# Modulation sums moved from the first feed-forward to the first projection and the index scores

## The edit

All 48 tiles of `w_ada` are loaded, multiplied and reduced during IN1, with three buffers instead of two: first the 32 of columns 16 to 47, in slabs 1 to 12, then the 16 of columns 0 to 15, four in each of slabs 13 to 16. The first 32 reduced tiles go to DRAM in eight groups of four (256 KB each) and come back into a region of SBUF that is free before the index scores. The sums of columns 0 to 15 run on TensorE after products 14 to 17 of IN1. Of the others, 16 take the place of the 16 filler products, and 16 stand one behind each of the first 16 index scores. FFN1 has no sums any more. The modulation is added in two parts.

```diff
-    ADA = [at(f"ADA{b}", [P, KT_N, P], A_R + 65536 + 8192 + 4096 * b) for b in range(2)]
-    RED = [at(f"RED{b}", [P, P], A_R + 65536 + 16384 + 512 * b) for b in range(2)]
+    ADA = [at(f"ADA{b}", [P, KT_N, P], A_R + 65536 + 4096 * b) for b in range(3)]
+    RED = at("RED", [P, 8, P], A_R + 65536 + 12288)
+    red_spill = nc.dram_tensor("red_spill", [8, P, 4 * P], F32, kind="Internal").ap()
+    ADA_FIRST, ADA_LATER = 16, 32
+    ADA_ORDER = [*range(ADA_FIRST, ADA_FIRST + ADA_LATER), *range(ADA_FIRST)]
+    ADA_OF_SLAB = {1: 2, **{m: 3 for m in range(2, 10)}, 10: 1, 11: 2, 12: 3, **{m: 4 for m in range(13, 17)}}
@@ gpsimd, ahead of the wait for the gating unit in IN1
+        def ada_load(n):
+            pool.dma_start(ADA[n % 3][:, :, :].rearrange("p k n -> p (k n)"), ada[ADA_ORDER[n], :, :]).then_inc(ada_loaded[n % 3], 16)
+        pool.wait_ge(silc_ready, 1)
+        ada_load(0)
+        ada_load(1)
+        for n in range(len(ADA_ORDER)):
+            pool.wait_ge(ada_loaded[n % 3], 16 * (n // 3 + 1))
+            pool.tensor_tensor(ADA[n % 3][:, :, :], ADA[n % 3][:, :, :],
+                               silc[:, :].unsqueeze(2).broadcast_to([P, KT_N, P]), ALU.mult).then_inc(ada_prod, 1)
+            if n:
+                pool.wait_ge(ada_red, n)
+            if n + 2 < len(ADA_ORDER):
+                ada_load(n + 2)
+            if n % 4 == 0 and 4 <= n <= ADA_LATER:
+                group = n // 4 - 1
+                pool.dma_start(red_spill[group, :, :], RED[:, 4 * (group % 2):4 * (group % 2) + 4, :].rearrange("p a n -> p (a n)")
+                               ).then_inc(red_spilled, 16)
@@ gpsimd, in FFN1: the loads and multiplications are gone; ahead of IN2
+        pool.wait_ge(red_spilled, 16 * ADA_LATER // 4)
+        for group in range(ADA_LATER // 4):
+            j, q = group // 2, group % 2 * 2
+            back = (CUQ[:, j, q:q + 2, LEAD_N:] if j < PE_TILES else
+                    CU[:, j, PAD + q * 2 * P:PAD + (q + 2) * 2 * P].rearrange("p (a n) -> p a n", a=2))
+            pool.dma_start(back, red_spill[group, :, :].rearrange("p (a n) -> p a n", a=2)).then_inc(red_back, 16)
@@ tensor, IN1
+        def ada_sum(n, red):
+            pe.matmul(TP[1][:, 1, ADA_ORDER[n]:ADA_ORDER[n] + 1], red, ones[:, 0:1], start=True, stop=True).then_inc(mod_col, 1)
+        def first_ada_sums(m):
+            for n in range(ADA_LATER + 4 * (m - 13), ADA_LATER + 4 * (m - 12)):
+                pe.wait_ge(ada_red, n + 1)
+                ada_sum(n, RED[:, n % 8, :])
         for m in range(13, 17):
             product(IN1 + m, m % 2, m // 2, XH, XL)
+            if m > 13:
+                first_ada_sums(m - 1)
...
         product(IN1 + 17, 1, 8, XH, XL)
+        first_ada_sums(16)
@@ tensor, FFN1
-                    if which == 0 and (up or m % 2):
-                        a = m if up else 8 + (m - 8) // 2
-                        ada_sum(grp, a)
...
-                for m, sums in ((3, (0,)), (4, (1, 2)), (5, (3, 4)), (6, (5, 6))):
-                    product(g0 + m, (g0 + m) % 2, (g0 + m) // 2, XH, XL)
-                    for a in sums:
-                        ada_sum(0, a)
-                group(0, 7)
+                group(0, 3)
@@ tensor, IN2, ahead of and between the index scores
-        idle_products(16, 0)
+        pe.wait_ge(red_back, 16 * ADA_LATER // 4)
+        for n in range(ADA_LATER // 2):
+            ada_sum(n, red_back_tile(n))
...
                 last.then_inc(idx_scores, 1)
+                if n < ADA_LATER // 2:
+                    ada_sum(ADA_LATER // 2 + n, red_back_tile(ADA_LATER // 2 + n))
@@ vector, IN1
+        def ada_reduce(n):
+            dve.wait_ge(ada_prod, n + 1)
+            if n >= ADA_LATER + 8:
+                dve.wait_ge(mod_col, n - 8 - ADA_LATER + 1)
+            elif n >= 8:
+                dve.wait_ge(red_spilled, 16 * ((n - 8) // 4 + 1))
+            dve.tensor_reduce(RED[:, n % 8, :], ADA[n % 3][:, :, :].rearrange("p k n -> p n k"), AX.X, ALU.add).then_inc(ada_red, 1)
+        def modulation(cols, norm_gain, at_scl):
+            seq(dve.tensor_tensor(mod[:, cols], TP[1][:, 1, cols], vec[:, VCOL["b_ada"] + cols.start:VCOL["b_ada"] + cols.stop], ALU.add))
+            dve.scalar_tensor_tensor(out=scl[:, at_scl:at_scl + 8], in0=mod[:, 3 * at_scl + 8:3 * at_scl + 16], scalar=1.0,
+                                     in1=vec[:, VCOL[norm_gain]:VCOL[norm_gain] + 8], op0=ALU.add, op1=ALU.mult).then_inc(mod_ready, 1)
+        ada_next = 0
         for m in range(20):
             if 0 < m < N_IN1 - 1:
                 lo(IN1 + m + 1, (m + 1) % 2)
             if 2 <= m < 10:
                 turned_tile(m - 2)
+            for _ in range(ADA_OF_SLAB.get(m, 0)):
+                ada_reduce(ada_next)
+                ada_next += 1
+            if m == 17:
+                dve.wait_ge(mod_col, ADA_FIRST)
+                modulation(slice(0, ADA_FIRST), "g_mix", 0)
@@ vector, FFN1 (in each product with a sum) and its end
-                        dve.wait_ge(ada_prod, grp * 12 + (a + 1))
-                        dve.wait_ge(mod_col, grp * 12 + (a + 1))
-                        dve.tensor_reduce(RED[a % 2][:, :], ADA[a % 2][:, :, :].rearrange("p k n -> p n k"), AX.X,
-                                          ALU.add).then_inc(ada_red, 1)
@@ vector, behind the index scores
+        dve.wait_ge(mod_col, ADA_FIRST + ADA_LATER)
+        modulation(slice(ADA_FIRST, ADA_FIRST + ADA_LATER), "g_mlp", 8)
```

More of the change, by code:

```diff
@@ L426, in build @@
     usq_ready, u_hi, u_split = sem("usq_ready"), sem("u_hi"), sem("u_split")
-    ada_loaded = [sem(f"ada_loaded{b}") for b in range(2)]
+    ada_loaded = [sem(f"ada_loaded{b}") for b in range(3)]
+    red_spilled, red_back = sem("red_spilled"), sem("red_back")
     ada_prod, ada_red, mod_col, mod_ready = sem("ada_prod"), sem("ada_red"), sem("mod_col"), sem("mod_ready")
@@ L565, in slabs_of, with red_back_tile @@
             body(m, g, g % 2, g // 2)
+    ADA_FIRST, ADA_LATER = 16, 32
+    ADA_ORDER = [*range(ADA_FIRST, ADA_FIRST + ADA_LATER), *range(ADA_FIRST)]
+    ADA_OF_SLAB = {1: 2, **{m: 3 for m in range(2, 10)}, 10: 1, 11: 2, 12: 3, **{m: 4 for m in range(13, 17)}}
+    assert sum(ADA_OF_SLAB.values()) == len(ADA_ORDER) and sum(ADA_OF_SLAB[m] for m in range(1, 13)) == ADA_LATER
+    def red_back_tile(n):
+        j, q, at_q = n // 8, n % 8 // 2, n % 2 * P
+        if j < PE_TILES:
+            return CUQ[:, j, q, LEAD_N + at_q:LEAD_N + at_q + P]
+        return CU[:, j, PAD + n % 8 * P:PAD + (n % 8 + 1) * P]
     N_HF_BEFORE_OUT = 8 * 3 + 4
@@ L845, in _ @@
         pool.dma_start(spill_v, XT[:, :, :]).then_inc(spilled, 16)
[L848 to L863, removed]
         pool.wait_ge(slab_done, 1 + IN2 - 8)
         pool.dma_start(POSI[:, :], positions.broadcast_to([P, S])).then_inc(pos_loaded, 16)
[L866 to L875, removed]
         pool.wait_ge(spilled, 16)
@@ L1680, in turn_values @@
                 pe.wait_ge(turn_out, 8 + 2 * j + par - 1)
+                if j == 0 and par == 1:
+                    pe.wait_ge(mod_ready, 1)
                 for t in range(NT):
@@ L1815, in ffn @@
         def ffn(g0, which, xbase):
[L1816 to L1821, removed]
             def group(grp, m0=0):
@@ L1933, in _ @@
                 pe.wait_ge(psum_free[(g - 1) % 2], (g - 1) // 2 + 2)
+                pe.wait_ge(mod_ready, 2)
                 for t in range(NT):
@@ L2112, in _ @@
         dve.memset(RB[0:33, :], 1.0).then_inc(cleared, 1)
-        for n, s in enumerate((slab_done, psum_free[0], psum_free[1], usq_ready, mod_col, mod_col)):
+        for n, s in enumerate((slab_done, psum_free[0], psum_free[1], usq_ready)):
             dve.memset(keep[:, n:n + 1], 0).then_inc(s, 1)
@@ L2398, in group @@
                         lo(grp * 16 + (g + 1), 1 - b)
-                    if which == 0 and (m < 8 or m % 2):
-                        a = m if m < 8 else 8 + (m - 8) // 2
-                        dve.wait_ge(ada_prod, grp * 12 + (a + 1))
-                        dve.wait_ge(mod_col, grp * 12 + (a + 1))
-                        dve.tensor_reduce(RED[a % 2][:, :], ADA[a % 2][:, :, :].rearrange("p k n -> p n k"), AX.X,
-                                          ALU.add).then_inc(ada_red, 1)
                     if m < 8:
@@ L2449, in _ @@
         ffn(FFN1, 0, lambda k: 1.0)
[L2450 to L2455, removed]
         norm(D, RMS_EPS, KT_N, SQF, SSQF, first=7, between=lambda: lo(IN2 + 1, (IN2 + 1) % 2), last_on_pe=True)
```

## What the kernel has to compute

```python
# second block (the change concerns mod)
cond = silu(c)                                   # (1, 1024)
mod = einsum('bd,de->be', cond, w_ada) + b_ada   # 6144 values = 48 columns of 128
sh1, sc1, gt1, sh2, sc2, gt2 = split(mod, 6)
h = rmsnorm(x, g_mix) * (1 + sc1) + sh1          # needs columns 0 to 15
proj = h @ w_in                                  # q, k, v, qi, ki, wi, cu
logits = einsum('bthd,bsd->bths', qi, ki) * 64 ** -0.5
score = einsum('bth,bths->bts', wi, relu(logits))   # top 256 keys are taken
x = x + gt1 * (mixed @ w_out)                    # columns 16 to 23
h = rmsnorm(x, g_mlp) * (1 + sc2) + sh2          # columns 24 to 39
x = x + gt2 * (relu(h @ w_up) ** 2 @ w_down)     # columns 40 to 47
```

## The kernel as it stood

| what | value |
| --- | --- |
| time, median of 3 runs (lowest to highest) | 2672.82 us (2669.67 to 2678.74) |
| the profiled execution: time, span | 2672.25 us, 2670.3 us |
| busy, share of the span: PE, DVE, ACT, POOL | 96%, 58%, 37%, 16% |
| chain that ended last, by engine | PE 81%, DVE 9%, ACT 4%, issue 4% |
| mean granted TensorE clock | 0.985 of full |
| DVE busy in 100 to 150, 150 to 200, 200 to 250 us (inside IN1) | 9.44, 27.10, 10.05 us |
| PE busy and clock, 1310 to 1330 us (norm ahead of IN2) | 18.29 us, 0.74 |
| PE busy and clock, 1380 to 1430 us (most index scores) | 42.86 us, 1.00 |
| DMA moved, mean | 64 GB/s |

### Profiler output for the unedited kernel

The page is one execution under the profiler, slowest core; times in us unless marked ns, Lnnn a source line. Parts: engine busy times, 40 slices in busy tenths (PEclk is TensorE's granted clock), DMA queues, the critical chain, the costliest instruction groups (busy, mean ns, idle before and its releaser), DMA issues.

```text
span 2670.3 us, 29912 instructions
## 1 busy us (share of the span) xinstructions
PE 2553.0 (96%) x11284; PEld 2052.0 (77%) x11284; DVE 1538.6 (58%) x2107; ACT 983.9 (37%) x1464; POOL 425.8 (16%) x395
## 2 busy tenths in 40 slices
PE   7999899989999999999999998898999999999996
PEld 5888788877888888888774786665878888888875
DVE  5242785375344343346647988775356666666665
ACT  4111576133022021122215676435244443334441
POOL 0000664002121121111000320111001111111111
PEclk9999999999999999999899999999999999999998
DMA  4111122133222222221310111000211111111111
GB/s 169 41 47 35 40 80 70 55 141 104 71 94 80 80 95 71 87 95 64 142 36 8 44 52 37 5 8 20 103 40 56 40 53 51 64 56 45 47 48 71
DMA packets 54643, 169.77 MB, mean 64 GB/s; under 512 B 7559, under 2 KB 11399, under 8 KB 54471
## 3 DMA queue, kind: packets, MB, share of 16 engines
q1 hardware_dynamic: 36784, 104.01, 11.8%
q0 software_dynamic: 17728, 63.98, 6.9%
HBM read 151.79 MB, written 12.68 MB: 62 GB/s over the span
## 4 chain that ended last, share of the span: by engine, by line
PE 81%; DVE 9%; ACT 4%; issue 4%; DMA 0%; SPq 0%; DVEq 0%; POOL 0%; ACTq 0%; POOLq 0%
PE G L1547 38%; PE G L2052 13%; PE TP L2075 10%; PE G L1567 4%; PE TP L1982 2%; ACT TK L1321 2%; PE G L1900 1%; PE G L1916 1%; PE TP L1770 1%; PE G L1749 1%; PE TP L1590 1%; PE TP L1613 1%; PE TP L1720 1%; PE TP L1775 1%; ACT T L1307 1%
## 5 line engine op out<-in xcount | busy, mean ns | idle before, releaser
L1547 PE MATMUL G<-XH,whi 128*128 128x512 f32 x1232 | 388.9, 397 | 2.5 <-ACT T L1307 1.1
L1547 PE MATMUL G<-XL,whi 128*128 128x512 f32 x1232 | 380.4, 390 | 0.0
L1547 PE MATMUL G<-XH,wlo 128*128 128x512 f32 x1232 | 380.0, 390 | 0.0
L992 ACT ACTIVATE whi<-raw 128x1024 fp32r<-128x1024 f32 x119 | 125.3, 1053 | 417.5 <-PE G L1547 378.4
L1547 PEld LDWEIGHTS G<-XH,whi 128*128 128x128 f32 x1232 | 228.6, 188 | 53.2 <-issue 6.7
L1547 PEld LDWEIGHTS G<-XH,wlo 128*128 128x128 f32 x1232 | 231.5, 188 | 48.9
L1547 PEld LDWEIGHTS G<-XL,whi 128*128 128x128 f32 x1232 | 231.5, 188 | 48.8
L2124 DVE TENSOR_TENSOR wlo<-raw,whi 128x1024 fp32r<-128x1024 f32 x107 | 130.9, 1225 | 114.5 <-ACT whi L992 114.2
L2775 DVE SCALAR_TENSOR_TENSOR XT<-TP,mod,XT 128x512 f32<-128x512 f32 x214 | 160.4, 750 | 49.1 <-PE TP L2075 48.8
L2075 PE MATMUL TP<-UOH,RH 128*128 128x512 f32 x428 | 166.9, 390 | 2.6 <-issue 1.5
L2763 DVE TENSOR_TENSOR RL<-raw,RH 128x256 fp32r<-128x256 f32 x214 | 96.2, 452 | 126.5 <-ACT RH L1472 126.5
(11 more groups left out here) (352 smaller groups left out, 4723.9 us busy)
## 6 DMA issues: line engine op xcount, KB each, us to landing
raw<-slabs SPq DMA_DIRECT2D x183, 512.0 KB, 3.5
ADA<-ada POOLq DMA_DIRECT2D x48, 512.0 KB, 3.8
x_spill<-XT POOLq DMA_DIRECT2D x2, 4096.0 KB, 14.4
BIAS<-tab_spill POOLq DMA_DIRECT2D x8, 960.0 KB, 4.7
XT<-xT SPq DMA_DIRECT2D x8, 512.0 KB, 9.5
XRE<-xT POOLq DMA_DIRECT2D x8, 512.0 KB, 3.8
XRE<-x_spill POOLq DMA_DIRECT2D x8, 512.0 KB, 3.6
XT<-x_spill POOLq DMA_DIRECT2D x1, 4096.0 KB, 14.5
```

Source lines behind the costliest of these rows:

```text
L992: act.activation(whi[b][:, :, :].rearrange("p k n -> p (k n)"), raw[b][:, :], ACT.Copy).then_inc(hi_ready, 1)
L1547: last = pe.matmul(G[b][:, half, :], w[b][:, k, :], x[:, k, half * HALF:(half + 1) * HALF], start=(at_k == 0 and n == 0), stop=(at_k == KT ...
```

## Expected

TensorE was taken to set the pace. The terms -5.8 - 5 + 1.9 + 1.5 + 1 + 0.4 summed to -6.0 us, thus 2667 us, range 2658 to 2681 us.

## On the chip

The kernel now needs 0.96% more time.

The changed kernel takes 2702.02 us (median of 5 runs, 2695.81 to 2705.03) against 2674.60 us for the kernel before (5 runs, 2669.67 to 2678.74): a ratio of 1.0096, 95% interval 1.0074 to 1.0117. It is 27 us slower.

A forecast was written before the change was run, and what follows sets the result against it.

The forecast's parts named there:

- a gain in the feed-forward: First feed-forward: 5.8 us back from taking out 48 sums, and about 5 us at the stage's start.
- small charges elsewhere: First projection 1.9 and 1.5 us; index scores 1 us; modulation on VectorE behind the scores 0.4 us.
- free for the sums in place of the filler: Ahead of the index scores: sixteen late sums replace the sixteen filler products at no cost.
- 1 us for those among the scores: Index scores: sixteen sums between them, two taking 0.24 us against 0.20 us idle per pair, charged 1 us.
- the fall of the clock: Index scores: without filler the granted clock falls, half speed costs some 15 us, 2682 us; chance one in four.
- the one near 1310 us: Clock fall at 1310 us, to 0.74 of full, taken as the model for a fall at the scores.
- the idle 0.20 us per pair: Index scores: two scores and the rectification between them make a 1.49 us period, with 0.20 us idle.
- -5.8 us for 48 sums at 0.12 us: First feed-forward: TensorE spends 0.12 us between products per column sum; taking out 48 gives back 5.8 us.
- -5 us for a start held up by reductions: First feed-forward's start: chain runs through VectorE reductions of 1.98 us; about 5 of 5.8 lost us return.
- 3.4 us forecast: First projection: 1.9 us on TensorE for 16 sums, plus 1.5 us for late low halves of the weights.
- late low halves: First projection, slabs 10 to 13: VectorE full around the gating unit's normalization, weights' low halves a little late, 1.5 us.
- a place the forecast had called roomy: First projection: VectorE and GpSimd have room, 1.98 and 1.91 us a column tile, slabs of 11 to 13 us.

## Review

### Why the prediction was wrong

The forecast was 2667 us, a little faster, from a gain in the feed-forward and small charges elsewhere. Measured were 2702.0 us against 2674.6.

**Main cause: the granted TensorE clock in the index scores.** The change swapped the filler ahead of the scores (16 single matmuls of 512 columns, 4.2 us together) for 16 column sums and put 16 more sums among the scores. The stage grew from 55 to 93.5 us, +38.5 us, with the granted clock at 0.50 from 1400 to 1460 us where it had been 1.00. With all 32 late sums moved to an earlier wait, ahead of the filler, which was put back, and nothing else undone, the stage took 55.0 us at clock 1.00 and the kernel 2671.4 us, beside 2672.2 us for the kernel before in the same session. That settles the cause: undoing these two moves took away the whole loss of 27.4 us, and what was then left of the change was within noise (0.9980 to 1.0007).

The step of the forecast that failed is the price of these two moves: free for the sums in place of the filler, and 1 us for those among the scores. Together they cost 38.5 us. The forecast did name the fall of the clock as the way to a slower kernel, gave it one chance in four and 15 us; it came, and cost more, for three reasons.

- *It blamed only the missing filler.* Leaving the filler out of the kernel before, alone, cost 17.6 us (2692.5 us, stage 76.6 us). Putting 16 column sums among the scores of the kernel before, filler kept, cost 30 us (2705.0 us): the scores began at full clock, which fell within about 4 us. With the filler put back into the changed kernel the time stayed at 2706.4 us; with the sums moved from among the scores to behind them, without filler, it came down only to 2689.3 us. Either part was enough to bring the clock down.
- *It took the fall to be short, as the one near 1310 us had been.* That one began in a run of one-column matmuls and lasted from about 1311 to 1322 us; ten wide matmuls and 16 of 128 columns ran in its second half, and the clock was full again ahead of the next products. The scores did not end it so soon: in three traced kernels with no sum among them they ran at half clock for 60 us, into the longest row blocks. So a fall at the entry costs the stage 22 us (77 instead of 55). Single runs of the kernel before without filler went down to 2678.9 us, so it is not always that long.
- *It priced a sum among the scores by the idle 0.20 us per pair.* Even at full clock a sum lengthened the period of a score by 0.40 us, from 0.75 to 1.15. At half clock a short score takes 2.09 us with a sum and 1.11 without, a longer one 2.52 and 1.38: 8 x 0.98 + 8 x 1.14 = 17 us for the sixteen. This and the 22 us for the clock make up the 38.5.

The clock fell behind column sums, and not because something stood between the scores: with one wide matmul of 0.23 us in the same 16 places it stayed at 1.00 and the stage took 63.8 us. Whether the one column or the full float32 format of the sums makes the difference, no run separates. The Trainium skill, "TensorE: Matmul & The Clock Gate" (Part 1, The HAM clock gate), says that the half rate is the default and that activity of the array releases it. The trace agrees, but shows that "busy" in a profile row is not that activity: PE read busy for 57.96 of 60 us at clock 0.50.

**The feed-forward: right in direction, mis-sized.** The forecast was -5.8 us for 48 sums at 0.12 us and -5 us for a start held up by reductions, together -10.8. It became 17.6 us shorter (681.3 to 663.7 us). What was mis-sized is the price of a sum: 0.12 us is its own piece in the chain, but two products and a sum take 0.28 us more than two products alone. Putting 45 sums of a constant tile back cost 12.8 us in the trace of the stage, 0.28 to 0.29 us each, thus an estimated 13.7 us for 48 (the median of the kernel rose by 9.3 us, so part of it came back later). The other 4 us are the start, where 5 were forecast.

**The first projection: 3.4 us forecast, 8.9 measured** (with the four sums behind product 17)**.** The 16 sums cost 3.2 us there (0.79 us for four), not 1.9. The "late low halves" were expected around the gating unit, at 1.5 us; waits of 1.1 and 0.8 us did stand there. The larger share, 3.9 us, came from a place the forecast had called roomy: VectorE waited 9.6 us in slab 1 for the first tile to be loaded and multiplied, with the next weights queued behind. TensorE then waited 2.1 us, and the other 1.9 us are again the clock: it stood at 0.53 for the next 3.6 us, so that the product took 12.76 instead of 10.90 us. VectorE's mean busy time, some 20% before the change, said nothing of that. With no reduction in slab 1 the stage was 3.8 us shorter in the trace; the median of the kernel fell by 2.6 us, which is not clear of noise.

**The wait ahead of the scores: free in time, not for the clock.** Sixteen sums took 3.7 us and ended 0.2 us before the rotary embedding, so in time they were free, as forecast; what was not free is that the clock was at half when the scores began. Nor is there room for more: 32 of them in such a wait took 9.7 us, partly at half clock, and held up the scores.

Arranged so that the clock stays full in the scores, the move is a small gain. With 16 sums in the wait, filler, no sums among the scores, 16 sums behind them and the later start in the first projection the kernel took 2663.3 us, 0.9970 of the kernel before (0.9960 to 0.9981).

### What to carry to other kernels

Before taking out matmuls that compute nothing, look at the granted clock on both sides and at whether the stage behind can raise it again by itself. A stage may run at full clock and yet take long to get back there, as the index scores did here (64 of the 128 rows, full float32; 60 us at half clock), so what stands ahead of it and among it sets its speed. Price a tiny matmul by the period of the stream with and without it, not by its own row; and where an engine runs in order, ask when the first of a new chain's operands arrives, not how busy the engine is on average.

### What the runs showed of the hardware

- The clock has a memory in the score stage: the same matmuls ran 55 us at 1.00 when they entered at full clock with nothing between them (kernel before, and six others), and 60 us at 0.50 before recovering when they entered at half (three kernels without filler ahead of them: 76.6, 77.6 and 76.7 us).
- A float32 sum over partitions (128x1 output, two records) costs a dense stream 0.28 us, of which its piece of the chain shows 0.12; back to back 16 of them take 3.7 us, 0.23 each.
- A wait of 2.07 us in the middle of dense products was followed by 3.6 us at a granted clock of 0.53: it cost 3.9 us, not 2.1.
- At full clock the first scores come every 0.75 us; with a column sum behind each every 1.15 us, with a wide matmul behind each every 1.27 us. That is 0.40 and 0.52 us for work that takes 0.23 us elsewhere. The Trainium skill, "TensorEngine Tiling (Array Packing)" (Overview), says that matmuls of at most 64 rows can share the array as independent tiles; neighbouring scores here lie in different 64 rows. That a full-height matmul between them ends such sharing fits these numbers, but no run isolates it.
